# First FFN units on the residual without its root, and seven of the final sums ahead of the last down unit

## What was changed

Each residual tile is now also multiplied by the norm's gain as soon as it is added up (`x_gained`). Gate 0 and up 0 multiply these tiles, without the reciprocal root; VectorE applies the reciprocal root to gate 0's result on its way out of the bank (ScalarE copied it before), and to block 0's convolved and activated rows ahead of their product with up 0's result. The sum of squares moves between gate 0 and up 0. Gate 1 is the first unit that takes the normalised tiles, made from `x_gained` and the reciprocal root. At the end, the sums of the first seven squared tiles stand ahead of the last down unit and only the eighth behind it; ScalarE multiplies each finished residual tile by the final gain, and VectorE's last step is two products over four tiles each in place of eight over one. Two small roots of a constant are added in ScalarE's order, ahead of the first square and before the seventh down block.

```diff
-        ybuf = tiled(c8b.take("y_out", KD * NY), KD)
+        gained_words = c8b.take("residual_gained", KD * NF)
+        x_gained, ybuf = tiled(gained_words, KD), tiled(gained_words[:, 0:KD * NY], KD)
...
 # TensorE
-                    if x == ("gate", 0, 0):
+                    if x == ("up", 0, 0):
                         pe.wait_ge(r_sq, KD)
                         for k in range(KD):
                             last = pe.matmul(PS[7][:, 0:NF], ones, xsq[:, k], start=(k == 0), stop=(k == KD - 1))
                         last.then_inc(r_sum, 1)
+                    if x == ("down", KD - 1, 1):
+                        pe.wait_ge(e_sq, KD - 1)
+                        for k in range(KD - 1):
+                            pe.matmul(PS[7][:, 0:NY], ones, xsq[:, k, 0:NY], start=(k == 0), stop=False,
+                                      skip_group_check=True)
...
                     for k in range(blocks_of(x)):
                         if x == ("gate", 0, 0):
+                            pe.wait_ge(r_g, k + 1)
+                        elif x == ("gate", 1, 0):
                             pe.wait_ge(r_n, k + 1)
-                        v = {"out": lambda: mixT[:, k], "gate": lambda: xf[:, k], "up": lambda: xf[:, k, own_cols],
+                        z = xf if m else x_gained
+                        v = {"out": lambda: mixT[:, k], "gate": lambda: z[:, k], "up": lambda: z[:, k, own_cols],
...
                 pe.wait_ge(e_sq, KD)
-                for k in range(KD):
-                    last = pe.matmul(PS[7][:, 0:NY], ones, xsq[:, k, 0:NY], start=(k == 0), stop=(k == KD - 1))
-                last.then_inc(e_sum, 1)
+                pe.matmul(PS[7][:, 0:NY], ones, xsq[:, KD - 1, 0:NY], start=False, stop=True, skip_group_check=True
+                          ).then_inc(e_sum, 1)
 # ScalarE
                     if kind == "out":
+                        if m == 0:
+                            nc.scalar.activation(epsc[:, 2:3], epsc[:, 0:1], ACT.Sqrt)
                         act.wait_ge(r_cp, m + 1)
                         nc.scalar.activation(xsq[:, m], xres[:, m], ACT.Square).then_inc(r_sq, 1)
-                    elif kind == "gate":
+                    elif kind == "gate" and m:
...
                     elif half:
+                        if m == KD - 2:
+                            nc.scalar.activation(epsc[:, 3:4], epsc[:, 0:1], ACT.Sqrt)
                         act.wait_ge(f_dn, m + 1)
                         nc.scalar.activation(xsq[:, m, 0:NY], xres[:, m, own_cols], ACT.Square).then_inc(e_sq, 1)
+                        nc.scalar.activation(ybuf[:, m], xres[:, m, own_cols], ACT.Copy, scale=vec("norm_final_g", m)
+                                             ).then_inc(e_g, 1)
 # VectorE
+                    if f == 0:
+                        link(dve.tensor_tensor(cv[0], cv[0], rinv8[:, own_cols], ALU.mult))
...
                         dve.tensor_tensor(xres[:, m], PS[unit_bank[x]][:, 0:NF], xres[:, m], ALU.add
                                           ).then_inc(r_cp, 1)
+                        dve.wait_ge(r_cp, m + 1)
+                        dve.tensor_scalar(x_gained[:, m], xres[:, m], vec("norm_ffn_g", m), None, ALU.mult
+                                          ).then_inc(r_g, 1)
...
                         dve.wait_ge(r_ri, 1)
+                        dve.tensor_tensor(gbuf[0], PS[unit_bank["gate", 0, 0]][:, 0:NF], rinv8, ALU.mult
+                                          ).then_inc(f_g, 1)
                         for k in range(KD):
-                            dve.scalar_tensor_tensor(out=xf[:, k], in0=xres[:, k], scalar=vec("norm_ffn_g", k),
-                                                     in1=rinv8, op0=ALU.mult, op1=ALU.mult).then_inc(r_n, 1)
+                            dve.tensor_tensor(xf[:, k], x_gained[:, k], rinv8, ALU.mult).then_inc(r_n, 1)
...
                 dve.wait_ge(e_ri, 1)
-                for k in range(KD):
-                    dve.scalar_tensor_tensor(out=ybuf[:, k], in0=xres[:, k, own_cols], scalar=vec("norm_final_g", k),
-                                             in1=rinv8[:, 0:NY], op0=ALU.mult, op1=ALU.mult).then_inc(e_y, 1)
+                dve.wait_ge(e_g, KD)
+                for k in range(0, KD, 4):
+                    dve.tensor_tensor(ybuf[:, k:k + 4], ybuf[:, k:k + 4],
+                                      rinv8[:, 0:NY].unsqueeze(1).broadcast_to([P, 4, NY]), ALU.mult).then_inc(e_y, 4)
```

More of the change, by code:

```diff
@@ L2191, in build @@
             sem("final_recip"), sem("final_scaled"))
+        r_g, e_g = sem("residual_gained"), sem("final_gained")
         def taken_unit(eng, x):
```

## The computation

```
x  = x + concat(ya, yb, yc) @ w_out
h  = rmsnorm(x, g_ffn) @ w_up          # rmsnorm(x, g) = x * rsqrt(mean(x*x) + 1e-6) * g
up, gate = h[..., :2816], h[..., 2816:]
gc = conv_b + sum over j of conv_w[j] * (gate, j rows earlier or later)   # three taps along the tokens
x  = x + (silu(gc) * up) @ w_down
y  = rmsnorm(x, norm_final_g)
```

## The kernel as it stood

| | before |
|---|---|
| time, median of 3 runs | 682.88 us (682.51 to 683.11) |
| the profiled execution's own time | 682.38 us |
| its span, slowest core (core 6) | 680.6 us |
| spans of the 8 cores | 668.3 to 680.6 us |
| mean granted clock of the cores | 0.966 to 0.986 |
| TensorE busy | 641.5 us, 94% of the span |
| VectorE busy | 314.7 us, 46% |
| ScalarE busy | 169.1 us, 25% |
| GpSimd busy | 75.3 us, 11% |
| moved by DMA | 69.70 MB, 102 GB/s over the span |

### One profiled run, no edit

How to read it: one execution, slowest core, us unless ns; L and a number is a source line. 1 busy time by engine, 2 the same in 40 slices (tenths; PEclk the granted TensorE clock), 3 DMA queues, 4 the chain that set the end, 5 groups by cost and what they waited for, 6 DMA issues and landing times. The chain is left out here.

```text
span 680.6 us, 15233 instructions; the slowest of 8 cores (668.3 to 680.6 us)
## 1 busy us (share of the span) xinstructions
PE 641.5 (94%) x6596; PEld 523.4 (77%) x6596; DVE 314.7 (46%) x738; ACT 169.1 (25%) x336; POOL 75.3 (11%) x160
## 2 busy tenths in 40 slices
PE   3999999999978999999999999999999799999995
PEld 3788787888955754685676569777779799999995
DVE  4736336555795566761333563434324154444102
ACT  6512222110142423340032113221224211111001
POOL 0100002100154344011100000000000011111000
PEclk9999999999997999995899999997999899999999
DMA  8711111110411122023220000000018798899400
GB/s 253 236 63 62 63 63 63 62 63 32 125 44 37 55 69 73 20 68 90 97 68 2 2 1 3 3 1 1 2 38 349 245 336 280 274 296 347 175 1 34
DMA packets 20688, 69.70 MB, mean 102 GB/s; under 512 B 3935, under 2 KB 4802, under 8 KB 20622
## 3 DMA queue, kind: packets, MB, share of 16 engines
q1 hardware_dynamic: 17934, 59.81, 26.0%
q0 software_dynamic: 2688, 8.92, 4.5%
HBM read 67.71 MB, written 1.01 MB: 101 GB/s over the span
## 5 line engine op out<-in xcount | busy, mean ns | idle before, releaser
L245 PE MATMUL bank<-normed_hi,w_in_hi 128*128 128x344 f32 x240 | 81.0, 337 | 10.6 <-DVE w_in_lo L1052 8.3
L2240 PE MATMUL bank<-ffn_in,ffn_w 128*128 128x140 f32 (+1 forms) x704 | 83.8, 282 | 1.9 <-DVE ffn_in L2336 1.9
L2240 PEld LDWEIGHTS bank<-ffn_in,ffn_w 128*128 128x128 f32 x704 | 83.6, 190 | 2.1 <-DVE ffn_in L2336 2.1
L246 PE MATMUL bank<-normed_hi,w_in_lo 128*128 128x344 f32 x240 | 78.2, 326 | 0.0
L247 PE MATMUL bank<-normed_lo,w_in_hi 128*128 128x344 f32 x240 | 78.2, 326 | 0.0
L245 PEld LDWEIGHTS bank<-normed_hi,w_in_hi 128*128 128x128 f32 x240 | 46.4, 193 | 20.5 <-issue 8.4
L246 PEld LDWEIGHTS bank<-normed_hi,w_in_lo 128*128 128x128 f32 x240 | 46.5, 194 | 0.0
L247 PEld LDWEIGHTS bank<-normed_lo,w_in_hi 128*128 128x128 f32 x240 | 46.5, 194 | 0.0
L2240 PE MATMUL bank<-inner,ffn_w 128*128 128x138 f32 x352 | 41.7, 280 | 0.0
L2240 PEld LDWEIGHTS bank<-inner,ffn_w 128*128 128x128 f32 x352 | 41.6, 190 | 0.0
L1716 PE MATMUL bank<-latentsT,queries_catT 128*128 128x512 f32 x72 | 38.4, 626 | 0.1
(11 more groups left out here) (330 smaller groups left out, 1065.1 us busy)
## 6 DMA issues: line engine op xcount, KB each, us to landing
ffn_w<-in_w_up SPq DMA_DIRECT2D x44, 512.0 KB, 5.4
ffn_w<-in_w_down SPq DMA_DIRECT2D x16, 704.0 KB, 8.8
w_in_raw<-in_w_in SPq DMA_DIRECT2D x21, 512.0 KB, 4.4
xT_raw<-in_xT SPq DMA_DIRECT2D x8, 516.0 KB, 10.7
ffn_w<-in_w_out SPq DMA_DIRECT2D x8, 512.0 KB, 8.6
constants<-in_c_const SPq DMA_DIRECT2D x1, 629.0 KB, 14.8
spread_heads<-in_c_spread SPq DMA_DIRECT2D x1, 576.0 KB, 4.8
residual<-in_x_own SPq DMA_DIRECT2D x1, 560.0 KB, 10.9
```

Source lines behind the costliest of these rows:

```text
L245: pe.matmul(out, w[0], x[0], start=first, stop=False)
L246: pe.matmul(out, w[1], x[0], start=False, stop=False)
L2240: last = pe.matmul(bank[:, 0:n], w[:, k], v, start=(k == 0 and half == 0), stop=(k == blocks_of(x) - 1 and (kind != "down" or half == 1)))
```

## On the chip

The edit saved 0.7% of the run time.

| | before | after |
|---|---|---|
| time, median of 5 runs each | 683.11 us (682.51 to 684.27) | 679.08 us (676.14 to 682.26) |
| ratio after to before | | 0.993, interval 0.9909 to 0.9951 |
| the profiled execution's own time | 682.38 us | 676.14 us |
| its span, slowest core (core 6 in both) | 680.6 us | 674.3 us |
| TensorE busy | 641.5 us | 636.0 us |

The ratio times the 682.88 us of before is 678.1 us; the interval is a gain of 3.3 to 6.2 us.

A forecast was written before the change was run, and what follows sets the result against it. Where the change acts, TensorE and two serial chains were taken to alternate. From 682.9 us, 2.5 us at the start and 0.7 us at the end were subtracted, giving 679.7 us, range 678.7 to 681.2.

The forecast's parts named there:

- 2.5 us at the start of the FFN: Gate 0 no longer waits for the root; gate 1 ends near 549.7 us instead of 552.2: gain 2.5 us.
- 0.7 us at the end: Final products: two instead of eight save 0.85 us, of which closer stores may take back 0.2: gain 0.7 us.
- From there it runs 125.39 us without a gap, 1,056 matmuls at 0.119 us: TensorE before the change, from the first normalised tile: no idle time, so a unit of 16 costs 1.9 us.
- a loss of about 0.4 us that gate 0 bears before and gate 1 after: VectorE feeds eight normalised tiles in 2.29 us, slower than TensorE eats them: about 0.4 us lost in either kernel.
- Gate 1 was to start 6.1 us after the last output product: Sums, root, reciprocal, gate product and one tile let gate 1 start near 547.2 us, with 0.4 to 0.5 us idle.
- The seven sums put ahead of the last down unit bring nothing: TensorE is busy there: that unit ends about 1.65 us later, one sum follows instead of eight; the two cancel.
- The early load of the root's table: Root's table loaded early on ScalarE: claimed to be off the path, with no term in the sum.
- The final products: End of kernel: eight products of 2.27 us become two of 552 elements at 0.7 us each, 0.85 us less.
- the strongest way to a longer time: Broadcast-operand final products at 7.4 ns an element: 8.1 us instead of 2.27, time 686.2 us; slower had chance 0.03.

The follow-up runs named there:

- the start of the change alone: Whole change with eight sums behind the last down unit, eight three-operand final products and the late table load put back: ratio to before 0.995 (0.992 to 0.998).
- the end of the change alone: Kernel before plus seven early sums, early table load, final gain on ScalarE and two final products: ratio 0.9993 (0.9962 to 1.0025).

## Afterwards

### Why the prediction was too small

The forecast was 679.7 us, 3.2 us less than before: 2.5 us at the start of the FFN, 0.7 us at the end. Measured was a ratio of 0.993 (0.9909 to 0.9951), 4.8 us less (3.3 to 6.2), 678.1 us. The direction and the place were right; the gain at the start was taken too small.

The main cause of the gain is that TensorE no longer idles around the sums of the residual's squares: gate 0, the first unit of the feed-forward part, now runs ahead of them, and up 0 runs while their root and reciprocal are made. Before, TensorE stood still for 0.84 us ahead of them and 1.93 us behind; after the change 0.29 us is left. That is worth two things, told here from the last 72 records of output products, each product being two records, to the end of the last down unit:

- Time without work. On cores whose granted clock is low early in this stretch, the start of the change alone shortened it from 140.80 to 137.79 us, by 3.0 us, where 2.5 us had been forecast. The idle time is 2.5 us of that (0.84 + 1.93 - 0.29). Another 0.2 us is the eight sums, 1.92 us in the chain instead of 2.16 us. The last 0.3 us is put down to gate 0's slow feed, which is gone: 125.39 us for 1,056 records before, where the 121.32 us for 1,024 records with the start of the change scale to 125.1 us.
- Clock. On cores that keep the full clock through the output products, the same run shortened it from 140.65 to 136.11 us, by 4.5 us. There, the granted clock fell to 0.50 behind the gaps before the change, to a mean of 0.57 over 3 us, and the 1,056 gate, up and down product records took 126.91 us instead of 125.39 us. With both gaps of the kernel before filled by products whose results are thrown away, and gate 0 moved by less than 0.1 us for it, the records took 125.39 us on all eight cores, three of which kept the full clock through the output products.

The Trainium skill, page "TensorE: Matmul & The Clock Gate", section "HAM oscillation — how this bites in real kernels", tells of a kernel whose waits between bursts of matmuls made the engine start each burst at the lower clock. The trace agrees in that the matmuls behind the waits lost clock: 17 records in 3 us behind the gaps, 27 where the clock was back. It differs in that gate 0 started at 1.00 and the clock fell only then, and in that the waits here are for ScalarE and VectorE and not for transfers and, with 0.84 and 1.93 us, shorter.

Point by point:

- "From there it runs 125.39 us without a gap, 1,056 matmuls at 0.119 us": this step failed. It was read from the slowest core alone, and held on four cores of eight; on the other four the same records took 126.91 to 126.94 us. The 1.5 us between them hung on the idle time, and the change gives it back. The forecast's sum had no term for it. With the end's gain, the whole change takes 3.8 us from the last stage of the cores whose clock is low early in it, which is near the 3.2 us of the forecast, and 5.4 us from that of the others.
- VectorE making the eight normalised tiles slower than TensorE eats them, "a loss of about 0.4 us that gate 0 bears before and gate 1 after": mis-sized. The product with two operands makes eight tiles in 1.81 us, the one with three in 2.29 us; with the three operands put back into the whole change, 0.27 us was lost, and gate 1 bears no such loss that can be seen at two operands. The forecast's terms were also added up too high: gate 1's start at 547.2 us, 1.9 us for the unit and the 0.4 us loss give its end at 549.5 us, and not at 549.7 us. The 0.4 us and these 0.2 us cover what the forecast's 2.5 us fall short of the 3.0 us by.
- Gate 1 was to start 6.1 us after the last output product, with 0.4 to 0.5 us of idle time ahead of it: 5.98 us and 0.29 us were measured.
- "The seven sums put ahead of the last down unit bring nothing": right. With all eight put behind it again, gate 1's start to the end of the final reciprocal took 125.67 us, as in the whole change. TensorE is busy up to the last down unit in either order, so a sum ahead of it costs there what it saves behind.
- The early load of the root's table was taken to be off the path. At the first norm it is: before the change, the root already started 0.02 us after the sums' end. At the final norm it is off the path only because it is early. The load of 1.28 us stood behind the last square before, hidden by the eight sums; behind the last tile's product with the gain, which ends at 668.54 us after the change, it would end at 669.82 us, where the root starts at 668.84 us. So by an estimate from these rows the single sum would lose about 1.0 us without it; no run was made of that.
- The final products: 1.4 us forecast, 1.38 us measured, instead of 2.27 us. The estimate of 0.7 us for one product does not follow from the one row behind it: 0.28 us for 138 elements gives 1.1 us for 552 in proportion. A gain at the end of 0.7 us was forecast, and it is 0.8 us (9.17 - 6.73 us from the last down unit's end to the span's end, less the 1.65 us that the sums only moved). With the end of the change alone the trace left a gain of 0.3 to 0.8 us; its ratio of 0.9993 (0.9962 to 1.0025) is too wide to show it.
- What was named as the strongest way to a longer time, that the product with a broadcast operand runs at the reciprocal's pace of 7.4 ns an element, did not come: the first of the two products of 552 elements takes 0.73 us in the chain.

The Trainium skill, page "VectorE: DVE Perf Modes", section "The TRN2 errata — SBUF-src ops pay a fixed extra latency per instruction", has a fixed cost in each VectorE instruction, (N + 151) / 0.96 ns for an fp32 sum of two tensors; an estimate from it for 552 elements is 0.73 us, and this trace agrees, with 0.73 us for a product with a broadcast operand.

Whole spans differ between the two profiled executions by more than the stage: 680.6 to 674.3 us is 6.3 us, the stage of core 6 gave 3.8 us of it. The other 2.5 us lie ahead of the stage, which begins at 530.63 us before and at 528.13 us after on that core. No instruction there was changed, the start differs by over 10 us between cores of one execution (518.49 to 530.63 us before), and no experiment was made on it. The measured 4.8 us can do without it, as the last stage gives 3.8 to 5.4 us. How much of the 1.5 us of clock reached the measured time stays open: the time is that of the slowest core, the slowest core of the seven profiled executions of this case had the low clock early in the stage in six, and the interval of 3.3 to 6.2 us holds either end.

### What to carry to other kernels

Where a reduction, a root and a reciprocal stand between two runs of matmuls, let the first matmuls behind them take the data without the factor and apply it to their results: the chain is then hidden behind work that is needed anyway. This holds where the factor is one number for each token, the same for all channels that a product sums over. Where a shorter chain takes the place of a longer one, look for what the longer one hid, as here a table load. Price such a gap by its idle time and by the granted clock behind it, and read the clock on every core, since the slowest core of one trace can be the one that doesn't show the loss. Putting work ahead of the last unit of an engine that has no pause there gains nothing; it must go into a gap.

### What was not expected of the hardware

- Each core of the kernel before had one slow stretch in this stage. On cores that ran the last 72 records of output products slowly (10.5 us instead of 8.83 us) the clock stayed at 1.00 behind the two gaps of 0.84 and 1.93 us; on the others it fell there. Which core is of which kind changes from run to run: core 0 was of the first kind in the trace before and of the second in the trace after. What decides it was not tried.
- The slow stretch early in the stage stands behind idle time of TensorE too: 0.61 and 1.62 us ahead of the 72 records, which cores of both kinds have. The change leaves it as it is, and after the change it still parts the two kinds by 1.7 us (139.44 and 137.76 us to the end of the last down unit). Whether filling these gaps gives it back was not tried.
- Independent products of two tensors of 128x140 followed each other on VectorE every 0.23 us (1.81 us for eight), and those with a third operand, a gain for each partition, every 0.29 us (2.29 us for eight).
